# Third feed-forward: up and gate blocks as a 256- and a 512-column stream instead of three passes

### What is the reference?

```python
h = rmsnorm_2(x, norm_ffn[l])
ug = causal_dwconv(h @ w_ffn_in[l], conv_w[l], conv_b[l])
u, g = jnp.split(ug, 2, axis=-1)
x = x + (jax.nn.silu(g) * u) @ w_ffn_out[l]
```

### What does the change do?

```diff
...
+        part3 = sqf[:, 0:2 * T]
...
+                    hi_in_loop(i, U_FFN3, 1)
+                    if not last:
+                        act.wait_ge(unit_done, i * 3 + U_FFN3)
+                        act.wait_ge(b_sum, i + (n0 - 1))
+                        nc.scalar.activation(k_n(part3, 2), wk[:, 0:2, T:2 * T], ACT.Copy).then_inc(a_low, 1)
...
                 nc.scalar.activation(t3_s, conv_a, ACT.Tanh, scale=0.5).then_inc(tanh_out, 1)
+                if form == "middle":
+                    act.wait_ge(unit_done, i * 3 + (U_FFN3 + 1))
+                    act.wait_ge(a_sum, i + n0)
+                    nc.scalar.activation(k_n(part3, 2), wk[:, 2:4, T:2 * T], ACT.Copy).then_inc(b_low, 1)
                 conv_start(i, 1, b_s, conv_b, 0, b_out)
...
+            def summed(i, bank, dst, low_sem, sum_sem, out_sem):
+                dve.wait_ge(low_sem, i + 2 * FI)
+                nc.vector.tensor_tensor(k_n(dst, 2), wk[:, bank:bank + 2, 0:T], k_n(part3, 2), ALU.add) \
+                    .then_inc(sum_sem, 1)
+                dve.wait_ge(sum_sem, i + 2 * FI)
+                nc.vector.tensor_tensor(k_n(dst, 2), k_n(dst, 2), bcast(rstd_b[:], 2), ALU.mult).then_inc(out_sem, 1)
...
+                    summed(i, 0, a_s, a_low, a_sum, a_out)
+                else:
+                    scaled(i, 0, a_s, base + 1 if first else i * 3 + base, a_out)
...
                 taps(i, 0, a_s, conv_a, 22)
-                scaled(i, wk[:, 1], b_s, base + 2 if first else i * 3 + (base + 1), b_out)
+                if form == "middle":
+                    summed(i, 2, b_s, b_low, b_sum, b_out)
+                else:
+                    scaled(i, 2, b_s, base + 2 if first else i * 3 + (base + 1), b_out)
...
-                def col_unit(slot, j):
-
-                    if parted:
+                def col_unit(slot, j, whole):
+
+                    if not whole:
                         split_tile(slot, 0, wk[:, 2 * j])
                         return split_tile(slot, 1, wk[:, 2 * j + 1])
-                    col_tile(slot, 0, wk[:, j, 0:T])
-                    return col_tile(slot, 1, wk[:, j, T:2 * T])
-
-                a_free, b_free = (a_sum, b_sum) if parted else (a_out, b_out)
-
-                def step(i, opens=False, spreads=False):
-
+                    col_tile(slot, 0, wk[:, 2 * j, 0:T])
+                    return col_tile(slot, 1, wk[:, 2 * j, T:2 * T])
+
+                def step(i, opens=False, spreads=False, whole=False, free=(a_sum, b_sum), n_free=n0 if parted else n0 - 1):
+
+                    a_free, b_free = free
                     pe.wait_ge(lo_done, i * 3 + base)
-                    pe.wait_ge(a_free, i + n0)
+                    pe.wait_ge(a_free, i + n_free)
                     if spreads:
                         split_tile(s2, 0, wk[:, 0])
                         spread(n, acc[:, 0])
                         split_tile(s2, 1, wk[:, 1]).then_inc(unit_done, 1)
                     else:
-                        col_unit(s2, 0).then_inc(unit_done, 1)
+                        col_unit(s2, 0, whole).then_inc(unit_done, 1)
                     pe.wait_ge(lo_done, i * 3 + (base + 1))
-                    pe.wait_ge(b_free, i + n0)
-                    col_unit(s0, 1).then_inc(unit_done, 1)
+                    pe.wait_ge(b_free, i + n_free)
+                    col_unit(s0, 1, whole).then_inc(unit_done, 1)
...
-                    step(1, opens=True)
-                with pe.Fori(2, FI) as i:
+                    step(1, opens=True, **({} if parted else {"free": (a_out, b_out), "n_free": n0}))
+                with pe.Fori(2, FI if parted else FI - 1) as i:
                     step(i)
+                if not parted:
+                    step(FI - 1, whole=True)
...
```

More of the change, by code:

```diff
@@ L704, in conv_start, with ffn3_step @@
                         .then_inc(conv_0, 1)
-            def ffn3_step(i, last):
+            def ffn3_step(i, form):
                 n0 = 2 * FI
-                if i is not None and not (isinstance(i, int) and i == 0):
-                    hi_in_loop(i, U_FFN3, 1)
-                else:
+                first, last = form == "first", form == "last"
+                if first:
                     hi(U_FFN3 + 2)
-                if isinstance(i, int) and i == 0:
                     hi(U_FFN3 + 3)
                 else:
+                    hi_in_loop(i, U_FFN3, 1)
[3 more added lines that the diff above has]
+                        nc.scalar.activation(k_n(part3, 2), wk[:, 0:2, T:2 * T], ACT.Copy).then_inc(a_low, 1)
                     hi_in_loop(i, U_FFN3, 2)
@@ L718, in ffn3_step @@
                 nc.scalar.activation(t3_s, conv_a, ACT.Tanh, scale=0.5).then_inc(tanh_out, 1)
+                if form == "middle":
+                    act.wait_ge(unit_done, i * 3 + (U_FFN3 + 1))
+                    act.wait_ge(a_sum, i + n0)
+                    nc.scalar.activation(k_n(part3, 2), wk[:, 2:4, T:2 * T], ACT.Copy).then_inc(b_low, 1)
                 conv_start(i, 1, b_s, conv_b, 0, b_out)
-                if not (isinstance(i, int) and i == 0) and not last:
+                if form == "middle":
                     hi_in_loop(i, U_FFN3, 3)
                 act.wait_ge(h_out, i + (n0 + 1))
-                if not (isinstance(i, int) and i == 0) and not last:
+                if form == "middle":
                     act.wait_ge(unit_done, i * 3 + (U_FFN3 + 2))
@@ L726, in ffn3_step @@
                 nc.scalar.activation(dst[:, 0:2], k_n(h3_s, 2), ACT.Copy).then_inc(hh_out, 1)
-            ffn3_step(0, False)
+            ffn3_step(0, "first")
             with act.Fori(1, FI - 1) as i:
-                ffn3_step(i, False)
-            ffn3_step(FI - 1, True)
+                ffn3_step(i, "middle")
+            ffn3_step(FI - 1, "last")
             for b in range(BANKS):
@@ L1376, in scaled @@
                 dve.wait_ge(unit_done, unit_end)
-                nc.vector.tensor_tensor(k_n(dst, 2), halves(bank), bcast(rstd_b[:], 2), ALU.mult).then_inc(out_sem, 1)
+                nc.vector.tensor_tensor(k_n(dst, 2), halves(wk[:, bank]), bcast(rstd_b[:], 2), ALU.mult) \
+                    .then_inc(out_sem, 1)
+                dve.wait_ge(out_sem, i + (2 * FI + 1))
+            def summed(i, bank, dst, low_sem, sum_sem, out_sem):
[4 more added lines that the diff above has]
+                nc.vector.tensor_tensor(k_n(dst, 2), k_n(dst, 2), bcast(rstd_b[:], 2), ALU.mult).then_inc(out_sem, 1)
                 dve.wait_ge(out_sem, i + (2 * FI + 1))
@@ L1389, in taps, with ffn3_step @@
                                                        op0=ALU.mult, op1=ALU.add).then_inc(signal, 1)
-            def ffn3_step(i, last):
+            def ffn3_step(i, form):
                 n0, base = 2 * FI, U_FFN3
-                first = isinstance(i, int) and i == 0
+                first, last = form == "first", form == "last"
                 if first:
@@ L1399, in ffn3_step @@
                     lo_in_loop(i, base, 1)
-                scaled(i, wk[:, 0], a_s, base + 1 if first else i * 3 + base, a_out)
+                if form == "middle":
+                    summed(i, 0, a_s, a_low, a_sum, a_out)
+                else:
+                    scaled(i, 0, a_s, base + 1 if first else i * 3 + base, a_out)
                 if first:
@@ L1622, in ffn @@
                     pe.wait_ge(lo_done, base + 2)
-                    col_tile(s1, 0, wk[:, 1, 0:T])
+                    col_tile(s1, 0, wk[:, 2, 0:T])
                     spread(n, wk[:, 3, T:])
-                    col_tile(s1, 1, wk[:, 1, T:2 * T]).then_inc(unit_done, 1)
+                    col_tile(s1, 1, wk[:, 2, T:2 * T]).then_inc(unit_done, 1)
                 if f == 0:
```

### Where does the old version spend its time?

How to read it: one execution, slowest core, us unless ns; L and a number is a source line. 1 busy time by engine, 2 the same in 40 slices (tenths; PEclk the granted TensorE clock), 3 DMA queues, 4 the chain that set the end, 5 groups by cost and what they waited for, 6 DMA issues and landing times.

```text
span 894.3 us, 14177 instructions
## 1 busy us (share of the span) xinstructions
PE 875.1 (98%) x5555; PEld 779.4 (87%) x5559; DVE 644.5 (72%) x806; ACT 437.5 (49%) x551; POOL 44.5 (5%) x50
## 2 busy tenths in 40 slices
PE   8999999999999999999999999999999999999995
PEld 5888888888998888888888999898998999999994
DVE  5685765767667676776776867666776888778776
ACT  6444444445334454444544545557434565555552
POOL 1100000002141000000001001200000000000000
PEclk9999999999999999999999999999999999999998
DMA  8866565545533468576466554434745446555531
GB/s 260 281 216 206 172 202 189 178 155 175 188 128 119 141 212 273 181 227 212 146 196 173 138 147 102 146 102 117 253 142 188 142 165 211 182 193 188 168 136 47
DMA packets 118303, 156.42 MB, mean 175 GB/s; under 512 B 4188, under 2 KB 104076, under 8 KB 118140
## 3 DMA queue, kind: packets, MB, share of 16 engines
q1 hardware_dynamic: 115964, 150.19, 53.0%
q0 software_dynamic: 1200, 4.68, 1.5%
q10 hardware_dynamic: 1104, 1.05, 0.4%
HBM read 154.84 MB, written 1.07 MB: 174 GB/s over the span
## 4 chain that ended last, share of the span: by engine, by line
PE 84%; DVE 9%; ACT 3%; DMA 2%; issue 1%; SPq 0%; DVEq 0%; ACTq 0%
PE wk L1443 29%; PE acc L1553 22%; PE wk L1468 16%; PE wk L1466 8%; DVE w_lo L839 3%; PE wk L1803 1%; DMA raw<-in_ffn_w 1%; PE acc L1775 1%; ACT w_hi L428 1%; ACT w_hi L435 1%; PE acc L1788 1%; DVE w_lo L845 1%; DMA raw<-in_w_in 1%; DVE xhl L850 1%; DVE work L1387 1%
## 5 line engine op out<-in xcount | busy, mean ns | idle before, releaser
L1443 PE MATMUL wk<-xhl,w_hi 128*128 128x256 f32 x1472 | 272.7, 287 | 1.6 <-DVE arena L1041 1.3
L1468 PE MATMUL wk<-xhl,w_hi 128*128 128x512 f32 x704 | 250.8, 399 | 0.0
L845 DVE TENSOR_TENSOR w_lo<-raw,w_hi 128x2048 fp32r<-128x2048 f32 x83 | 190.0, 2289 | 80.3 <-ACT w_hi L435 79.8
L1443 PEld LDWEIGHTS wk<-xhl,w_hi 128*128 128x128 f32 x1472 | 230.3, 192 | 6.1 <-issue 4.4
L1443 PE MATMUL wk<-xhl,w_lo 128*128 128x256 f32 x736 | 208.1, 283 | 0.0
L1466 PE MATMUL wk<-xhl,w_lo 128*128 128x256 f32 x704 | 199.3, 283 | 1.8 <-issue 0.8
L435 ACT ACTIVATE w_hi<-raw 128x2048 fp32r<-128x2048 f32 x83 | 157.9, 1904 | 26.7 <-PE wk L1443 26.6
L1468 PEld LDWEIGHTS wk<-xhl,w_hi 128*128 128x128 f32 x704 | 133.0, 189 | 32.1
L1553 PE MATMUL acc<-w_hi,hhl 128*128 128x512 f32 x480 | 153.6, 391 | 1.1 <-DVE w_lo L845 1.1
L839 DVE TENSOR_TENSOR w_lo<-raw,w_hi 128x2048 fp32r<-128x2048 f32 x56 | 129.4, 2314 | 24.3 <-ACT w_hi L428 24.2
L1443 PEld LDWEIGHTS wk<-xhl,w_lo 128*128 128x128 f32 x736 | 140.9, 191 | 0.0
(11 more groups left out here) (250 smaller groups left out, 919.8 us busy)
## 6 DMA issues: line engine op xcount, KB each, us to landing
raw<-in_ffn_w SPq DMA_DIRECT2D x65, 1024.0 KB, 5.4
raw<-in_w_in SPq DMA_DIRECT2D x26, 1024.0 KB, 6.6
raw<-in_w_ffn_in SPq DMA_DIRECT2D x22, 1024.0 KB, 5.1
raw<-in_w_ffn_out SPq DMA_DIRECT2D x11, 1024.0 KB, 4.8
raw<-in_w_out SPq DMA_DIRECT2D x8, 1024.0 KB, 4.8
arena<-bias_scratch POOLq DMA_DIRECT2D x4, 512.0 KB, 6.0
raw<-in_cmp_w_k SPq DMA_DIRECT2D x2, 1024.0 KB, 5.3
raw<-in_cmp_w_v SPq DMA_DIRECT2D x2, 1024.0 KB, 5.6
```

The source lines that it names most:

```text
L845: nc.vector.tensor_tensor(w_lo[:, s], raw[:, s], w_hi[:, s].bitcast(F32), ALU.subtract) \
L1443: mm = nc.tensor.matmul(dst, w, v, start=start and n == 0, stop=stop and n == len(pairs) - 1, skip_group_check=True)
L1468: return nc.tensor.matmul(bank, wh[:, c, cols], xhl[:, c].rearrange("p n t -> p (n t)"), start=False, stop=c == DC - 1, skip_group_check=True)
```

### How fast was the old version?

| | |
|---|---|
| median of 3 runs | 895.31 us (894.59 to 895.65) |
| profiled execution | 896.43 us, span 894.3 us |
| TensorE matmul busy | 875.1 us (98%) |
| VectorE busy | 644.5 us (72%) |
| ScalarE busy | 437.5 us (49%) |
| granted TensorE clock | 0.995 of full speed over the span |

### What was predicted before the run?

TensorE was taken to bound the third feed-forward; nine steps saving 0.19 us each, 1.7 us in all, took 895.3 us to a forecast of 893.6 us, with a range of 892.9 to 896.0 us.

### Did it help?

New time over old: 1.0022, so close to no change.

The changed kernel takes 897.43 us (median of 8 runs, 896.94 to 898.62) where the kernel before takes 895.69 us (median of 8): the ratio is 1.0022, with a 95% interval of 1.0013 to 1.0032. It is slower by about 2 us (1.74 us between the medians), and outside the range that was given.

The account below looks back on a forecast made before the run.

Parts of the forecast that it names:

- The step time: Third feed-forward, inner step: bound by TensorE, falls from 16.98 us to the second feed-forward's 16.79 us, 0.19 us less.
- Nine gaining steps: Third feed-forward: TensorE streams without a gap, nine steps each save 0.19 us, 1.7 us in all, the last step unchanged.
- VectorE's loop: Third feed-forward, per step: with added sums and waits, VectorE needs an estimated 16.4 us against TensorE's 16.79, just keeping up.
- The slack: Third feed-forward: the weight pieces VectorE prepares are done some two us before TensorE needs them.
- The way to a slower kernel: Third feed-forward: semaphore gaps, late step 1 start push VectorE's loop to 17.4 us; about 898 us; chance slower 0.13.

### Why was the prediction wrong?

A step of the third feed-forward has two column units (gate and up) and one row unit; TensorE can start a unit only when VectorE has made the low part of its weights. The main cause of the slower time: VectorE comes late out of the opening of the stage, and the copies and sums of step 1 make it 2.5 us later still, at the one place where only 0.5 us of slack was left. TensorE stands for 2.2 us between the two column units of step 2, and its clock then drops to half for a while. With step 1 alone put back to three passes, and the other eight steps left changed, the kernel took 893.82 us against 895.64 us before (ratio 0.9981); with only the copies and sums of step 1 added to the old kernel, it took 899.04 us (ratio 1.004).

- **The step time, right.** That an inner step falls from 16.98 to 16.79 us was read from the second feed-forward, and the trace after shows 16.79 us. The kernel with step 1 put back gained 1.47 us between the first and the last row unit, where 8 x 0.19 = 1.52 was due. The Trainium skill, "TensorE: Matmul & The Clock Gate", section "Wait — 56ns, not 53.3ns?", gives a fixed cost of about 2.5 ns for each matmul at the full clock, so that two matmuls instead of three should save something. The direction agrees, but 0.19 us over the 32 chunk pairs of a step (two matmuls each now, three before) is 5.9 ns a pair here, and the measurement decides.
- **Nine gaining steps, wrong by one.** The prediction had TensorE streaming without a gap in all of them. The first row unit, which comes behind step 1's column units, waits for VectorE in either kernel (0.6 us before, 0.8 us after), so what TensorE saved in step 1 went into that wait.
- **VectorE's loop, right.** With the added copies and sums it was put at 16.4 us a step against TensorE's 16.79. Between the first adds of steps 1 and 2 the trace after has 735.23 - 718.82 = 16.41 us, and the later steps run at TensorE's 16.79 us.
- **The slack, wrong: this step failed.** The prediction said that VectorE's low parts are done some two us before TensorE needs them. That fits the settled steps, where the changed kernel's trace has 2.1 us for the second column unit (done at 782.59, used at 784.7 us) and the kernel before had 4.8. In step 1 VectorE is still behind: in the kernel before, the first row unit starts at 720.70 us straight behind a low part that is done at 720.65 us. The low part for the second column unit of step 2 was done only 0.5 us before its use (731.72 against 732.2 us), and 2.5 us more work turned this into a wait of 2.2 us. A loop that keeps up can't repay at once what it owed at the start.
- **The way to a slower kernel, half seen.** A late start in step 1 was named as the strongest case against the forecast, but priced as a pace of 17.4 us in all nine steps, and as slack that absorbs. It was a debt paid once.
- **The clock, not thought of.** After the wait the granted clock went to 0.50, the lower of its two levels, 1.2 of 2.4 GHz, and a chunk pair took 0.64 instead of 0.35 us. In the one trace with the wait filled by matmuls on zeros the clock stayed at 1.00, the pairs took 0.35 us, and the stage 1.50 us less, under a DMA share that was just as high. In the old kernel with the copies and sums added to step 1, one trace kept 1.00 behind a wait of 1.78 us and the other fell to 0.50, and the two differ by 1.48 us. The Trainium skill, "TensorE: Matmul & The Clock Gate", section "What's actually happening", says that the throttled state is the default and that activity releases it. The changed kernel's traces agree, with 0.50 behind the gap and 1.00 where the gap was filled; the wait of 1.78 us that left the clock at 1.00 shows that not every gap costs it.

The terms add up in the changed kernel's own trace, from first to last row unit. Across the wait the first matmuls of two chunk pairs start 732.56 - 729.85 = 2.71 us apart, where 0.35 us is usual: the wait costs 2.36 us. The second column unit of step 2 then takes 739.79 - 732.56 = 7.23 us, where a settled column unit takes (16.79 - 5.49) / 2 = 5.65 us, with 5.49 us for the row unit: the clock and the new start cost 1.58 us. Eight steps give back 8 x 0.19 = 1.52 us. 2.36 + 1.58 - 1.52 = 2.42 us, and 161.15 - 158.69 = 2.46 us were measured. The forecast was -1.7 us.

### What carries over to other kernels?

An engine whose loop is short enough on average can still set the end at the first turn, where it starts behind: read the slack at the first steps after a stage's opening from the trace, not only in the settled loop, before work is added to it. A form that pays in the inner steps may be left out of the opening ones, at the price of one step's gain. And a wait of TensorE is to be priced with what its clock may lose behind it, here 1.5 us on top of 2.4.

### What did the runs show of the hardware that was not expected?

Two traces of the kernel before with the copies and sums added to step 1 have the same wait of 1.78 us. The granted clock behind it stayed at 1.00 in one and fell to 0.50 in the other, and the second needed 1.48 us more from first to last row unit. It fell only after TensorE had begun again: the matmuls start at 733.05 us, and the clock is 1.00 until about 733.8 us. After the changed kernel's wait of 2.2 us it fell in both traces, within 0.5 us of the new start.

The clock also fell far from the change. In two of the seven traces, those of the kernel before and of the filled wait, it was at 0.50 from 26 to 28 us and 1.00 there in the other five, in code that is the same in all seven. TensorE had just run matmuls of 32 columns there, as in the changed kernel's trace, and in these two no wait of TensorE from 5 to 45 us was longer than 0.6 us. By the mean of 0.91 from 20 to 40 us that is an estimated 1.8 us of an execution's time, about as much as the whole effect that was measured here, so a stage is better compared by its own length in two traces than by two single times. What decides whether the clock falls was not tried.
